# Norm vectors on VectorE, and expert results combined in fp32r inside the next expert

## What was changed

Three things change. The gain and bias of the first three norms are applied by VectorE, each operation placed between the splits of weight pieces. The loop over the eight experts is written out for all engines (the second pass, for tokens beyond 128 of one expert, keeps a loop). The gate weight is applied to the expert's result in its own rows (wslot, one weight for each slot), that result is split into yeh and yel, and the combining is a selection by the transposed pick, as two fp32r matmuls for each half, into banks 6 and 7: its first token tile after the next expert's first gate chunk, its second after the first up chunk.

```diff
+        wslot = sb("wslot", [P, 1])
...
-        ye = view(D)
-        wsel = view(SEQ).rearrange("p (t s) -> p t s", t=TT)
+        yeh, yel = (a.rearrange("p k s -> p (k s)")[:, 0:D] for a in (chh, chl))
+        back = chh.rearrange("p k s -> p (k s)")[:, D:D + SEQ]
...
@@ gpsimd
-                if n == 3:
-                    break
-                pool.wait_ge(gb_in, 32 * (n + 1))
-                pool.wait_ge(xT_ps, HALF * TT * (n + 2))
-                for v, op in enumerate((ALU.mult, ALU.add)):
-                    if v:
-                        pool.wait_ge(tok_ok, 2 * n + 1)
-                    pool.tensor_tensor(tok[:], tok[:], gb[:, v:v + 1, :].to_broadcast([P, TT, D]), op).then_inc(tok_ok, 1)
@@ tensor
+            def combine(t):
+                for h in range(HALF):
+                    b, d = back[:, t * P:(t + 1) * P], slice(h * BANK, (h + 1) * BANK)
+                    pe.matmul(ps[:, 6 + h, :], b, yeh[:, d], start=True, stop=False)
+                    last = pe.matmul(ps[:, 6 + h, :], b, yel[:, d], start=False, stop=True)
+                last.then_inc(comb_ps, 1)
...
                 for c in range(NC):
+                    gate_up(c, 0)
+                    if c == 0 and not first:
+                        pe.wait_ge(ye_ok, 2 * j)
+                        pe.wait_ge(wT_ok, j)
+                        combine(0)
                     if c == 1:
                         pe.wait_ge(comb_ok, j * 2 + 1)
-                    gate_up(c, 0)
                     if c:
                         turn_hid(c - 1)
                     gate_up(c, 1)
+                    if c == 0 and not first:
+                        pe.wait_ge(comb_ok, j * 2)
+                        combine(1)
                     if c:
                         down(c - 1)
-                    if c == 2:
-                        pe.wait_ge(wsel_ok, j + 1)
+                    if c == 1:
                         for t in range(TT):
-                            last = pe.transpose(ps[:, 7, t * P:(t + 1) * P], wsel[:, t, :], ident)
+                            pe.transpose(ps[:, 7, t * P:(t + 1) * P], pick[:, t, :], ident)
+                        for t in range(TT):
+                            last = pe.matmul(ps[:, 7, SEQ:SEQ + 1], pick[:, t, :], comb[:, bass.ds(e, 1), t],
+                                             start=(t == 0), stop=(t == TT - 1))
                         last.then_inc(wT_ps, 1)
...
                 down(NC - 1)
-                pe.wait_ge(ye_ok, j * 2 + 2)
-                pe.wait_ge(wT_ok, j + 1)
-                if not final:
-                    pe.wait_ge(xe_ok, j + 2)
-                for t in range(TT):
-                    for h in range(HALF):
-                        last = pe.matmul(ps[:, 2 * t + h, :], back[:, t * P:(t + 1) * P], ye[:, h * BANK:(h + 1) * BANK],
-                                         start=True, stop=True)
-                    last.then_inc(comb_ps, 1)
-                pe.wait_ge(comb_ok, j * 2 + 2)
+                if final:
+                    pe.wait_ge(ye_ok, j * 2 + 2)
+                    pe.wait_ge(wT_ok, j + 1)
+                    combine(0)
+                    pe.wait_ge(comb_ok, j * 2 + 2)
+                    combine(1)
...
-            with pe.Fori(0, E - 1) as j:
-                expert(j)
-            expert(E - 1, final=True)
+            for j in range(E):
+                expert(j, j, first=(j == 0), final=(j == E - 1))
@@ scalar, expert
-                    if n == AT["down", 2]:
+                    if n == AT["down", 1]:
                         act.wait_ge(wT_ps, j + 1)
-                        act.copy(back, ps[:, 7, 0:SEQ]).then_inc(wT_ok, 1)
+                        act.copy(back, ps[:, 7, 0:SEQ])
+                        act.copy(wslot[:], ps[:, 7, SEQ:SEQ + 1]).then_inc(wT_ok, 1)
...
-                act.copy(ye[:, 0:BANK], ps[:, 4, :]).then_inc(ye_ok, 1)
+                act.wait_ge(wT_ok, j + 1)
+                for h in range(HALF):
+                    act.activation(yeh[:, h * BANK:(h + 1) * BANK], ps[:, 4 + h, :], ACT.Copy,
+                                   scale=wslot[:, 0:1]).then_inc(ye_high, 1)
@@ vector
+            def affine(n, v):
+                if v == 0:
+                    dve.wait_ge(gb_in, 32 * (n + 1))
+                    dve.wait_ge(xT_ps, HALF * TT * (n + 2))
+                else:
+                    dve.wait_ge(tok_ok, 2 * n + 1)
+                dve.tensor_tensor(tok[:], tok[:], gb[:, v:v + 1, :].to_broadcast([P, TT, D]),
+                                  (ALU.mult, ALU.add)[v]).then_inc(tok_ok, 1)
...
             rest_piece(dense_w, 0)
+            affine(0, 0)
             rest_piece(dense_w, 1)
+            affine(0, 1)
...
+            rest_piece(qkv_w, 2, 0)
+            affine(1, 0)
+            rest_piece(qkv_w, 3, 0)
+            affine(1, 1)
...
+            affine(2, 0)
             dve.wait_ge(log_ps, 1)
...
+            affine(2, 1)
             dve.wait_ge(lexp_ok, 1)
...
+            def gathered(j, t):
+                dve.wait_ge(comb_ps, j * 2 + t + 1)
+                dve.tensor_tensor(res[:, t, :], banks(6, 2), res[:, t, :], ALU.add).then_inc(comb_ok, 1)
...
                 for n in range(3, PER_EXPERT):
                     part, c = ORDER[n // 2]
-                    if n == 3:
-                        picker(wsel, e, comb, wsel_ok)
+                    if n in (4, 6) and not first:
+                        gathered(j - 1, (n - 4) // 2)
+                    if n == AT["down", 1]:
+                        dve.wait_ge(wT_ok, j + 1)
                         if not final:
                             picker(pick, e + 1, sel, pick_ok)
...
                     rest_piece(expert_w, PER_EXPERT, j)
-                dve.wait_ge(pieces, expert_w.done(PER_EXPERT, j))
-                dve.tensor_copy(ye[:, BANK:D], ps[:, 5, :]).then_inc(ye_ok, 1)
+                for h in range(HALF):
+                    d = slice(h * BANK, (h + 1) * BANK)
+                    dve.wait_ge(ye_high, HALF * j + h + 1)
+                    dve.scalar_tensor_tensor(out=yel[:, d], in0=ps[:, 4 + h, :], scalar=wslot[:, 0:1],
+                                             in1=yeh[:, d].bitcast(F32), op0=ALU.mult, op1=ALU.subtract).then_inc(ye_ok, 1)
                 if not final:
-                    rest_piece(expert_w, PER_EXPERT + 1, j)
-                for t in range(TT):
-                    dve.wait_ge(comb_ps, j * 2 + t + 1)
-                    dve.tensor_tensor(res[:, t, :], banks(2 * t, 2), res[:, t, :], ALU.add).then_inc(comb_ok, 1)
-                dve.wait_ge(comb_ok, j * 2 + 3)
-                if not final:
-                    rest_piece(expert_w, PER_EXPERT + 2, j)
+                    for n in range(1, 3):
+                        rest_piece(expert_w, PER_EXPERT + n, j)
+                if final:
+                    for t in range(TT):
+                        gathered(j, t)
+                    dve.wait_ge(comb_ok, j * 2 + 3)
```

More of the change, by code:

```diff
@@ L145, in hybrid_trunk @@
         pick = view(SEQ).rearrange("p (t s) -> p t s", t=TT)
-        back = view(SEQ)
         sg = view(2 * CH).rearrange("p (b n) -> p b n", b=2)
         hid = view(CH)
-        ye = view(D)
-        wsel = view(SEQ).rearrange("p (t s) -> p t s", t=TT)
         raw_more = view(ITEM)
+        yeh, yel = (a.rearrange("p k s -> p (k s)")[:, 0:D] for a in (chh, chl))
+        back = chh.rearrange("p k s -> p (k s)")[:, D:D + SEQ]
         xeh = parts[:, 0, 0:KD * P].rearrange("p (k s) -> p k s", k=KD)
@@ L205, in hybrid_trunk @@
         pick_ok = sem("pick_ok")
-        wsel_ok = sem("wsel_ok")
+        ye_high = sem("ye_high")
         wT_ps, wT_ok = sem("wT_ps"), sem("wT_ok")
@@ L355, in expert @@
                             load(expert_w, 2 * n + q, as_deep, deep(wg if part == "gate" else wu, q * (KD // 2), c * CH), j)
-            expert(0, 0)
-            with sp.Fori(1, E) as j:
+            for j in range(E):
                 expert(j, j)
@@ L648, in gather, with expert @@
                 last.then_inc(xe_ps, 1)
-            def expert(j, final=False):
+            def combine(t):
[4 more added lines that the diff above has]
+                last.then_inc(comb_ps, 1)
+            def expert(j, e, first=False, final=False):
                 def gate_up(c, part):
@@ L724, in _ @@
                 gather()
-                with pe.Fori(E, 2 * E - 1) as j:
-                    expert(j)
-                expert(2 * E - 1, final=True)
+                expert(E, 0, first=True)
+                with pe.Fori(E + 1, 2 * E - 1) as j:
+                    expert(j, j - E)
+                expert(2 * E - 1, E - 1, final=True)
             with pe.Else():
@@ L906, in _ @@
             round_xe(1)
-            with act.Fori(0, E - 1) as j:
-                expert(j)
-            expert(E - 1, final=True)
+            for j in range(E):
+                expert(j, final=(j == E - 1))
             act.wait_ge(flag_ok, 1)
@@ L1069, in keep_values @@
```

(37 more changed lines are left out.)

## The computation

```python
def layer_norm(x, g, b):
    mu = jnp.mean(xf, axis=-1, keepdims=True)
    var = jnp.mean(jnp.square(xf - mu), axis=-1, keepdims=True)
    y = (xf - mu) * lax.rsqrt(var + LN_EPS) * g + b

def moe_swiglu(x, w_router, w_gate, w_up, w_down):
    logits = jnp.einsum('bsd,de->bse', x, w_router)
    top_val, top_idx = lax.top_k(logits, TOP_K)            # 2 of 8
    gates = jax.nn.softmax(top_val, axis=-1)
    combine = jnp.einsum('bsk,bske->bse', gates, one_hot(top_idx, N_EXPERTS))
    out = jnp.zeros_like(x)
    for e in range(N_EXPERTS):                             # 1024 -> 3584 -> 1024
        out = out + combine[..., e:e + 1] * swiglu(x, w_gate[e], w_up[e], w_down[e])

x = layer_norm(ALPHA * x + mix, ln_g[l, 0], ln_b[l, 0])
x = layer_norm(ALPHA * x + ff, ln_g[l, 1], ln_b[l, 1])
```

## The kernel as it stood

| what | value |
|---|---|
| time, median of 3 | 1559.99 us (1559.4 to 1560.07) |
| profiled execution, own time and span | 1559.05 us, 1557.2 us |
| mean granted TensorE clock | 0.983 |
| busy share: PE, DVE, ACT, POOL | 96%, 75%, 60%, 2% |
| chain of waits: share of PE, DVE, issue | 92%, 4%, 2% |
| split of a piece on VectorE (L935), x405 | 2.29 us |
| rounding of a piece on ScalarE (L741), x405 | 1.92 us |
| VectorE subtraction of 128x512 from PSUM (L1180) | 0.68 us |
| combining matmul records (L708), x64 | 29.6 us busy |
| fp32r matmul of 512 columns in the chain of waits, start to start | 0.23 us |
| window 655 to 792 us: PE, DVE, ACT busy, granted clock | 135.88, 117.30, 97.77 of 137.00 us, 1.00 |

### One profiled run, no edit

The page is one execution under the profiler, slowest core; times in us unless marked ns, Lnnn a source line. Parts: engine busy times, 40 slices in busy tenths (PEclk is TensorE's granted clock), DMA queues, the critical chain, the costliest instruction groups (busy, mean ns, idle before and its releaser), DMA issues.

```text
span 1557.2 us, 20543 instructions
## 1 busy us (share of the span) xinstructions
PE 1495.9 (96%) x7875; PEld 1256.2 (81%) x7880; DVE 1164.0 (75%) x863; ACT 935.6 (60%) x686; POOL 35.4 (2%) x22
## 2 busy tenths in 40 slices
PE   8998999979999899999999999999999999999995
PEld 7977999969976688788878878878878887887883
DVE  4575544564455688888888888888888888888886
ACT  4344333343344477677777767767767777776772
POOL 0002000020000200000000000000000000000000
PEclk9998999999999799999999999999999999999998
DMA  9644565545521399899989979989989998998990
GB/s 318 225 149 146 179 189 188 190 132 169 194 73 55 127 377 365 320 344 367 367 300 384 372 284 372 371 295 368 370 331 343 370 365 308 369 364 307 368 360 29
DMA packets 207101, 432.22 MB, mean 278 GB/s; under 512 B 6796, under 2 KB 54372, under 8 KB 207060
## 3 DMA queue, kind: packets, MB, share of 16 engines
q1 hardware_dynamic: 205764, 427.04, 76.9%
q0 software_dynamic: 1296, 4.62, 0.9%
HBM read 430.58 MB, written 1.05 MB: 277 GB/s over the span
## 4 chain that ended last, share of the span: by engine, by line
PE 92%; DVE 4%; issue 2%; ACT 1%; DMA 0%; SPq 0%; DVEq 0%; ACTq 0%
PE ps L416 28%; PE ps L418 28%; PE ps L417 28%; PE ps L646 2%; PE ps L708 2%; PE ps L666 2%; PE ps L575 1%; PE ps L601 1%; DVE chl L956 1%; PE ps L587 1%; DMA raw<-in_a_w_in_dram 0%; DVE arena L1209 0%; DVE arena L1022 0%; PE ps L630 0%; DVE wl L935 0%
## 5 line engine op out<-in xcount | busy, mean ns | idle before, releaser
L935 DVE TENSOR_TENSOR wl<-raw,wh 128x2048 fp32r<-128x2048 f32 x357 | 815.4, 2291 | 266.3 <-ACT wh L741 264.4
L741 ACT CAST wh<-raw 128x2048 fp32r<-128x2048 f32 x357 | 682.9, 1917 | 369.4 <-PE ps L418 366.7
L416 PE MATMUL ps<-wh,parts 128*128 128x512 f32 x1480 | 585.0, 395 | 4.9 <-DVE parts L1180 1.4
L418 PE MATMUL ps<-wh,parts 128*128 128x512 f32 x1480 | 577.3, 390 | 0.0
L417 PE MATMUL ps<-wl,parts 128*128 128x512 f32 x1480 | 576.4, 389 | 0.0
L416 PEld LDWEIGHTS ps<-wh,parts 128*128 128x128 f32 x1480 | 277.9, 188 | 69.9 <-issue 7.5
L418 PEld LDWEIGHTS ps<-wh,parts 128*128 128x128 f32 x1480 | 277.7, 188 | 59.5
L417 PEld LDWEIGHTS ps<-wl,parts 128*128 128x128 f32 x1480 | 278.2, 188 | 55.2
L416 PE MATMUL ps<-chh,wh 128*128 128x256 f32 x736 | 211.7, 288 | 12.5 <-DVE chl L956 7.6
L417 PE MATMUL ps<-chl,wh 128*128 128x256 f32 x736 | 210.8, 286 | 0.0
L418 PE MATMUL ps<-chh,wl 128*128 128x256 f32 x736 | 210.6, 286 | 0.0
(11 more groups left out here) (137 smaller groups left out, 689.6 us busy)
## 6 DMA issues: line engine op xcount, KB each, us to landing
raw<-in_moe_w_gate_dram SPq DMA_DIRECT2D x104, 1024.0 KB, 7.0
raw<-in_moe_w_up_dram SPq DMA_DIRECT2D x96, 1024.0 KB, 7.3
raw<-in_moe_w_down_dram SPq DMA_DIRECT2D x88, 1024.0 KB, 6.7
arena<-in_moe_w_down_dram SPq DMA_DIRECT2D x24, 1024.0 KB, 6.9
arena<-in_moe_w_up_dram SPq DMA_DIRECT2D x16, 1024.0 KB, 6.8
raw<-in_a_w_in_dram SPq DMA_DIRECT2D x12, 1024.0 KB, 12.0
raw<-in_kv_w_dram SPq DMA_DIRECT2D x12, 1024.0 KB, 5.1
raw<-in_ffn_w_gate_dram SPq DMA_DIRECT2D x11, 1024.0 KB, 5.3
```

What stands on the lines that cost most here:

```text
L416: pe.matmul(out, sh, mh, start=start, stop=False)
L418: return pe.matmul(out, sl, mh, start=False, stop=stop)
L741: act.copy(wh[:, phase.split(k), :], phase.raw(k)).then_inc(high_ok, 1)
L935: dve.tensor_tensor(wl[:, s, :], phase.raw(k), wh[:, s, :].bitcast(F32), ALU.subtract).then_inc(low_ok, 1)
```

## Measured

Faster: a run takes 1.5% less time than it did.

| what | before | after |
|---|---|---|
| time, median (lowest to highest) | 1559.70 us (1559.01 to 1560.07, 4 runs) | 1535.76 us (1534.75 to 1540.25, 4 runs) |
| ratio, 95% interval | | 0.9854 (0.9839 to 0.9869) |
| profiled execution, time and span | 1559.05 us, 1557.2 us | 1540.25 us, 1538.5 us |
| granted clock, mean | 0.983 | 0.983 (0.986 to 0.987 in the other three runs) |

The kernel became 23.9 us faster; 1552.3 us had been forecast, with a range of 1547 to 1559 us.

The account below looks back on a forecast made before the run. The prediction took TensorE to bound the expert stage. From 1560.0 us it subtracted 5.5 us for seven expert boundaries and 2.4 us at the router, giving 1552.1 us, called 1552.3, range 1547 to 1559 us.

Parts of the forecast that it names:

- after the first two norms VectorE has slack, so nothing changes there: After the first two norms: moving gain and bias to VectorE was to change nothing, with no term in the sum.
- The router step: At the router: 128x8 operation freed from GpSimd, add delays gate arithmetic 1.3 us; rank copy about 519.5 instead of 521.93, 2.4 us gained.
- The expert boundary: Between two experts: 4.0 us lost instead of 4.8, including a new 1.7 us stall; seven give back about 5.5 us.
- worst case: Expert stage: VectorE a buffer late, boundary stalls 3.5 us instead of 1.7, first chunk as long again; 1571 us; slower 0.10.
- The end of the last expert: After the last expert: called even, combining shorter but its two halves sharing two banks; no term in the sum.

## Review

### Why the prediction was wrong

**Main cause.** The kernel became faster because GpSimd no longer applies the gain and bias of the norms. Before, each of its 128x2048 operations (4.8 us) kept VectorE's operations with two inputs in SBUF out until it ended. After the first and the second norm, two VectorE subtractions of 0.69 us stood behind two such operations and took 8.14 us together, and TensorE, which needs their result for its next product, waited 7.4 and 7.6 us and then worked on at half clock (0.50 for 5.6 us after the first). With the norm vectors moved alone the kernel took 1538.64 us, ratio 0.9871 (0.9854 to 0.9887), 20.4 us less than the 1559.07 us beside it; with the experts changed alone it took 1557.24 us, 1.8 us less. With GpSimd's work merely cut into eight instructions for each one, 11.6 us were gained, and with the same large instructions started behind the two subtractions, 13.4 us. The two separate gains add up to 22.2 of the 23.9 us; most of the rest is the 1.7 us at the router told of below.

**The step that failed** is "after the first two norms VectorE has slack, so nothing changes there". It priced that place at 0 us; it was worth 9.4 us from the first norm to the second and, in the kernel with the norm vectors moved alone, 8.6 us from the second to the third. VectorE was indeed busy for only 54% of the first of these stretches and 52% of the second before, and that was of no use: what counted was one short operation between a norm and the next product, and the prediction had no row from it. It had told of the same effect at the router, where a 128x8 operation took 3.92 us until GpSimd ended, and had not asked where else GpSimd's other four operations ran. One look at who waited longest for whom would have shown two waits of 7.5 us.

**The half clock was not in the sum either.** Before, the granted clock was 0.50 from 127.7 to 133.3 us, and TensorE started its 256-column products 0.21 us apart where it otherwise needs 0.12 us. Of the 9.4 us, 6.8 us are the shorter wait (7.4 less 0.6 us), and 2.6 us are left, about what 5.5 us at half clock cost (half of them, 2.8 us, by an estimate from the two distances). In "TensorE: Matmul & The Clock Gate", Part 1, the Trainium skill has the engine's clock fall to half when it stands idle and rise again with work; the trace agrees, with 7.4 us idle ahead of 0.50, and 1.00 where the wait was 0.6 us.

**The router step** forecast a gain of 2.4 us: the 128x8 operation would no longer wait for GpSimd, and the add on VectorE would take a part back. In the changed kernel the copy of the ranks, counted from the third norm, came 3.4 us earlier. The stretch from the third norm to the first expert product fell by 3.0 us in the changed kernel, but by 1.35 us with the norm vectors moved alone. The blocked operation fell from 3.9 to 0.2 us, and the add on VectorE took part of that back, as forecast. The 1.7 us between the two kernels are TensorE's: the router matmuls took 4.76 us in the one and 5.40 us in the other, the first gather 5.67 and 6.65 us (5.41 and 5.21 us before), at mean granted clocks of 0.73 and 0.68 over the stretch (0.70 before). Why the clock differed was not tried.

**The expert boundary** was right in mechanism and nearly in size. Before, TensorE lost 4.8 us between two experts to float32 combining and waits; the forecast was 4.0 us, with fp32r combining and a new TensorE wait of 1.7 us for the split of the next expert's second weight piece (piece 1), and 5.5 us gained over seven. Measured were waits of 1.57 to 1.62 us (11.3 us over seven), a period of 125.7 instead of 126.7 us and 6.0 us gained from first to last product. The waits for VectorE's split that the forecast named as its worst case did not grow beyond that: later pieces caught up. The forecast had priced that worst case at some 2 us worse than before at each boundary and 1571 us in all; its own terms (1.8 us more wait, and as much again in the first chunk, on top of 4.0 us) make at least 2.8 us and some 1577 us.

**The end of the last expert** was called even and became 4.4 us longer, 3.9 us with the experts changed alone. Before, the expert's result (ye) was copied in 0.7 us and eight matmul records took 3.70 us. After, ScalarE's scaled copy and VectorE's subtractions come one after the other, TensorE idles 2.2 us and does the eight combining matmuls 0.43 us apart, at half clock; and as both token tiles use the same two banks, the second waits 1.3 us for VectorE's addition. Up to VectorE's last addition this makes 3.1 of the 4.4 us. With the experts changed alone the first tile's matmuls went at full clock, 0.23 us apart, and that part was 1.9 us longer than before; so the forecast had left out the longer chain even without the clock.

Another 1.0 us (0.8 us with the experts changed alone) comes, by the trace, from an instruction that moved. VectorE loads the flag that says whether a second pass is wanted (L1260). Before, it did so ahead of the eighth expert; the changed kernel does it behind the eighth expert, and so between the last addition and the first operation of the last norm, which now start 5.2 us apart instead of 4.2 us. It was not tried with the load put back.

This is the chain of waits after:

```profile
1513.95 0.70 ACT chh L901
1514.67 1.42 DVE chl L1246 x2
1516.14 0.65 PE ps L645
1516.79 0.43 PE ps L646
1517.22 0.43 PE ps L645
1517.65 0.44 PE ps L646
1518.11 1.23 DVE res L1207
1519.39 0.80 PE ps L645
...
1522.77 0.56 DVEq L1260
...
1523.76 2.91 issue
```

and before:

```profile
1537.04 0.70 DVE arena L1209
1537.78 3.71 PE ps L708 x8
1541.52 1.24 DVE res L1214
...
1542.85 2.85 issue
```

So the experts' part of the change gave only 1.8 us in all: 6.0 gained inside, about 4 given back at the end.

**What stays open.** In the profiled execution after, the clock was half from about 424 to 438 us, in the attention, and the stretch from second to third norm took 180.58 us, against 175.06 us in the kernel with the norm vectors moved alone, whose trace has full clock there:

```profile
424.00:438.00 14.00, 13.87 (x55) 10.79 (x54) 5.50 (x20) 5.75 (x12) 0.00 (x0) 0.51 0.00 0
```

```profile
420.00:438.00 18.00, 15.89 (x97) 12.09 (x97) 9.86 (x30) 7.53 (x17) 0.00 (x0) 1.00 0.16 56
```

These 5.5 us are about what sets this execution (1540.25 us) apart from the other three (1534.75 to 1535.94 us, higher mean clock), but those left no trace. Just ahead of it TensorE waited 1.3 us; it waited as long there before and with the norm vectors moved alone, at full clock. So what lowered the clock is open. Nor was it tried which part of the gain at the expert boundary comes from the loop written out and which from the combining.

### What to carry to other kernels

Before work is called free because it runs on an idle engine, look at what the other engines' operations took while it ran: the same operation at 0.69 us and at 8.14 us for two is a wait that the busy share counts as work. Long GpSimd elementwise operations beside VectorE belong where no critical VectorE operation follows, or in small pieces, or on VectorE itself, which needed 2.28 us for what took GpSimd 4.8 us. Cutting has its price: after a norm GpSimd then took 18.56 us instead of 9.66. When a loop is written out, look where the instructions around it end up: here a small load that fell behind the last round stands in the chain of waits for about 1 us. And read the longest waits of the bottleneck engine over the whole span, not only in the stage that the change seems to be about.

### What the runs showed of the hardware

GpSimd and VectorE kept each other out instruction by instruction. With GpSimd's operation running first, VectorE operations with two inputs in SBUF (the subtraction behind a norm, tile chl, and the weight split) and a small one from SBUF to SBUF with one input (router, 3.92 us for 128x8) waited for its end; VectorE operations that read PSUM went on at their usual time meanwhile (four scalings of 128x128 out of PSUM took 1.36 us from 117.81 us, while GpSimd ran from 117.53 us, and 1.36 us elsewhere; a 128x16 copy out of PSUM at the router in 0.17 us). Between two GpSimd instructions one VectorE operation got in: of the two subtractions one (3.24 us) got in after GpSimd's first operation, the other started at 122.8 us and took 4.99 us, until the second had ended, and with GpSimd's work in sixteen instructions two subtractions took 1.95 us. The exclusion goes both ways: with GpSimd's work started behind the subtractions, a VectorE split got in after its first operation, and its second one, started at 124.86 us, had to wait until that split ended at 126.93 us and took 6.56 us, where 4.83 us had been the longest in the kernel before.

The Trainium skill states this in "SBUF — State Buffer", section "Who interferes with whom": the two engines share a pair of SBUF ports that one instruction holds from start to end; VectorE operations with two SBUF inputs (against a GpSimd instruction that reads SBUF) or in a 2-port mode need it, and those with at most one SBUF input outside these modes do not. This case's traces agree for the operations with two SBUF inputs and for those that read PSUM, with the numbers above. That the 128x8 operation with one SBUF input waited fits a 2-port mode, but no run here shows in which mode it ran.

Such a wait shows in the profile as a longer busy time of the blocked operation, not as idle time: before, TensorE's wait is put down to the VectorE line, and GpSimd appears in none of the waits.

Writing the loop out also removed thirteen ScalarE table loads of 1.28 us: seven at the loop's first rounding and seven at its first silu became one. ScalarE's loads weren't in the chain of waits at the first boundary before: there it went from VectorE's copy of ye (L1209) to the combining matmuls.
